# Attention masks added by VectorE with the maximum, and prompt products of probabilities and values in four column quarters

**Profiler page.** How to read it: one execution, slowest core, us unless ns; L and a number is a source line. 1 busy time by engine, 2 the same in 40 slices (tenths; PEclk the granted TensorE clock), 3 DMA queues, 4 the chain that set the end, 5 groups by cost and what they waited for, 6 DMA issues and landing times.

```text
span 1757.7 us, 27924 instructions
## 1 busy us (share of the span) xinstructions
PE 1659.7 (94%) x11000; PEld 1502.4 (85%) x11000; DVE 1016.3 (58%) x1432; ACT 775.7 (44%) x1038; POOL 311.0 (18%) x346
## 2 busy tenths in 40 slices
PE   5999999999989999999999899699999999999990
PEld 5999999999979999988999788578888888888870
DVE  5312412277754333233565423689999899898975
ACT  5222211133333333233311122378777787878860
POOL 0000301000011112211011400023333333333310
PEclk9999999999989999999999999799999999999995
DMA  5312523221323223465843322689999999999967
GB/s 191 125 66 99 182 78 134 82 85 61 110 92 111 87 90 103 132 197 181 300 137 108 112 72 73 245 317 378 378 377 373 373 376 401 390 387 383 389 237 311
DMA packets 124026, 365.70 MB, mean 208 GB/s; under 512 B 20225, under 2 KB 80193, under 8 KB 97714
## 3 DMA queue, kind: packets, MB, share of 16 engines
q1 hardware_dynamic: 103346, 312.77, 48.8%
q0 software_dynamic: 19344, 46.99, 7.3%
q10 hardware_dynamic: 1232, 4.46, 0.7%
HBM read 330.41 MB, written 68.52 MB: 227 GB/s over the span
## 4 chain that ended last, share of the span: by engine, by line
PE 91%; DVE 4%; DMA 3%; ACT 1%; issue 1%; POOL 0%; SPq 0%; DVEq 0%; POOLq 0%; ACTq 0%
PE ps L809 14%; PE ps L811 14%; PE ps L810 14%; PE ps L1211 6%; PE ps L1213 6%; PE ps L1212 6%; PE ps L1234 3%; PE ps L1236 3%; PE ps L1235 3%; PE ps L983 2%; PE ps L1131 2%; PE ps L1133 2%; PE ps L1200 2%; PE ps L1132 2%; PE ps L958 2%; DMA part<-expert_out_scratch 1%
## 5 line engine op out<-in xcount | busy, mean ns | idle before, releaser
L809 PE MATMUL ps<-part,part 128*128 128x256 f32 (+2 forms) x1784 | 556.4, 312 | 12.1 <-DVE part L1842 7.3
L811 PE MATMUL ps<-part,part 128*128 128x256 f32 (+2 forms) x1784 | 543.2, 304 | 0.0
L810 PE MATMUL ps<-part,part 128*128 128x256 f32 (+2 forms) x1784 | 543.0, 304 | 0.0
L2049 DVE TENSOR_TENSOR part<-part,part 128x2048 fp32r<-128x2048 f32 x192 | 438.9, 2292 | 54.4 <-ACT part L1498 49.1
L1498 ACT ACTIVATE part<-part 128x2048 fp32r<-128x2048 f32 x192 | 368.4, 1920 | 123.8 <-PE ps L1213 87.4
L809 PEld LDWEIGHTS ps<-part,part 128*128 128x128 f32 x1784 | 341.7, 192 | 16.6 <-DVE part L1842 9.3
L810 PEld LDWEIGHTS ps<-part,part 128*128 128x128 f32 x1784 | 342.2, 192 | 0.0
L811 PEld LDWEIGHTS ps<-part,part 128*128 128x128 f32 x1784 | 341.6, 191 | 0.0
L1211 PE MATMUL ps<-part,part 128*128 128x512 f32 x512 | 204.1, 399 | 4.5 <-DVE part L2055 3.5
L1213 PE MATMUL ps<-part,part 128*128 128x512 f32 x512 | 200.7, 392 | 0.0
L1212 PE MATMUL ps<-part,part 128*128 128x512 f32 x512 | 200.3, 391 | 0.0
(11 more groups left out here) (247 smaller groups left out, 2120.4 us busy)
## 6 DMA issues: line engine op xcount, KB each, us to landing
part<-w_gate SPq DMA_DIRECT2D x64, 1024.0 KB, 8.2
part<-w_up SPq DMA_DIRECT2D x64, 1024.0 KB, 7.4
part<-w_down SPq DMA_DIRECT2D x64, 1024.0 KB, 7.4
part<-w_in SPq DMA_DIRECT2D x25, 1024.0 KB, 5.2
part<-x_prompt SPq DMA_DIRECT2D x16, 512.0 KB, 3.6
part<-expert_out_scratch SPq DMA_DIRECT2D x8, 1024.0 KB, 10.1
gate_scratch<-part POOLq DMA_DIRECT2D x32, 192.0 KB, 2.8
part<-gate_scratch SPq DMA_DIRECT2D x4, 1088.0 KB, 8.5
```

What stands on the lines that cost most here:

```text
L809: mm(out, lhs[0](k), rhs[0](k), start=(k == 0), stop=False)
L810: mm(out, lhs[0](k), rhs[1](k), start=False, stop=False)
L811: last = mm(out, lhs[1](k), rhs[0](k), start=False, stop=(k == n - 1))
L2049: tt(elo[:, off % NSPL, :], eraw[:, off % NRAW, :], ehi[:, off % NSPL, :].bitcast(F32), ALU.subtract)\
```

**Timings so far.**

| | before |
|---|---|
| time, median of 3 runs | 1757.91 us (1756.33 to 1759.67) |
| profiled execution, its own time | 1759.51 us |
| span of its trace | 1757.7 us |
| TensorE (PE) busy, share of the span | 1659.7 us, 94% |
| VectorE (DVE) busy | 1016.3 us, 58% |
| ScalarE (ACT) busy | 775.7 us, 44% |
| share of PE in the chain that ended last | 91% |

**Reference program.**

```python
# prompt: queries and keys of one dilated sub-sequence, blocks of 128, each block sees itself and the block before
sc = jnp.einsum('bnqrhd,bnkrhd->bnrhqk', qb, kb).astype(jnp.float32) * SCALE
valid = ((dist >= 0) & (dist <= blk))[None] & (key_sub >= 0)
sc = jnp.where(valid[None, :, None, None], sc, NEG_INF)
lse = jax.nn.logsumexp(sc, axis=-1)
p = jnp.exp(sc - lse[..., None]).astype(v.dtype)
o = jnp.einsum('bnrhqk,bnkrhd->bnqrhd', p, vb)
# sample: 8 new positions of each of 8 sequences against cached and new keys
sc = jnp.einsum('bthd,btnhd->bthn', q, kg).astype(jnp.float32) * SCALE
sc = jnp.where(valid[None, :, None, :], sc, NEG_INF)
lse = jax.nn.logsumexp(sc, axis=-1)
p = jnp.exp(sc - lse[..., None]).astype(v_all.dtype)
return jnp.einsum('bthn,btnhd->bthd', p, vg), lse
```

**Change tried.** The identity matmuls that write the masks are gone from the prompt tiles of groups 0 and 1 and from all sample steps; the first score matmul of a bank starts its accumulation. VectorE adds the mask to the scores in PSUM and takes the maximum in the same instruction: four instructions for a prompt tile, one for each head, and one for a sample step. Group 2 of the prompt keeps its mask matmul and its one maximum. Each product of prompt probabilities and values, in all three groups, is written as four products of 32 query columns, each into its own 32 rows of PSUM.

```diff
@@ scores(n), TensorE
-            mask = cbf[:, BPAIR:BPAIR + P] if g == 2 else cbf[:, BPO + (2 - nb) * P:BPO + 2 * P]
-            for b in range(2):
+            mask = cbf[:, BPAIR:BPAIR + P]
+            for b in range(2 if g == 2 else 0):
                 mm(ps[:, 6 + b, 0:2 * nb * P].rearrange("p (h k) -> p h k", k=nb * P), identb,
                    mask.unsqueeze(1).to_broadcast([P, 2, nb * P]), start=True, stop=True)
...
-                        last = mm(out, qa, ka, start=False, stop=True, skip_group_check=True)
+                        last = mm(out, qa, ka, start=(g < 2 and i == 0 and part == 0), stop=True, skip_group_check=True)
@@ pv(n), TensorE
-                    last = mm(ps[:, 3 * (n % 2), HD * head:HD * head + HD], Pt[n % 2][:, nb * sl + kb, :],
-                              vg[n % 2][:, k, HD * head:HD * head + HD], start=(kb == 0), stop=(kb == nb - 1))
+                    for rows in (slice(32 * c, 32 * c + 32) for c in range(4)):
+                        last = mm(ps[rows, 3 * (n % 2), HD * head:HD * head + HD], Pt[n % 2][:, nb * sl + kb, rows],
+                                  vg[n % 2][:, k, HD * head:HD * head + HD], start=(kb == 0), stop=(kb == nb - 1),
+                                  skip_group_check=True)
@@ s_scores(n), TensorE
             for i, (k0, w, out) in enumerate(parts):
-                mm(out, identb, cbf[:, offs[g] + k0:offs[g] + k0 + w], start=(i == 0 or nk == 512), stop=True,
-                   skip_group_check=True)
-            for i, (k0, w, out) in enumerate(parts):
                 for hp in range(2):
...
-                    last = mm(out[64 * hp:64 * hp + 64, :], q, rhs, start=False, stop=True,
+                    last = mm(out[64 * hp:64 * hp + 64, :], q, rhs, start=(i == 0 or nk == 512), stop=True,
                               skip_group_check=True)
@@ prompt_max(n), VectorE
-            own.then_wait(v.tensor_reduce(stat[:, 0, :].rearrange("p (b i) -> p b i", i=2),
-                                          ps[:, 6:8, 0:2 * nk].rearrange("p b (i k) -> p b i k", k=nk), AX.X, ALU.max))
+            if n // NTILE == 2:
+                own.done(v.tensor_reduce(stat[:, 0, :].rearrange("p (b i) -> p b i", i=2),
+                                         ps[:, 6:8, 0:2 * nk].rearrange("p b (i k) -> p b i k", k=nk), AX.X, ALU.max))
+            else:
+                for sl in range(NH):
+                    sc = ps[:, 6 + sl // 2, nk * (sl % 2):nk * (sl % 2) + nk]
+                    own.done(v.tensor_tensor_reduce(sc, sc, cbf[:, BPO + 2 * P - nk:BPO + 2 * P], 1.0, -3.0e38, ALU.add, ALU.max,
+                                                    stat[:, 0, sl:sl + 1]))
+            dve.wait_ge(s("dve_own"), own.n)
@@ sample_max(n), VectorE
-            own.then_wait(v.tensor_reduce(mx1, flat(6)[:, 0:nk + NS], AX.X, ALU.max))
+            sc = flat(6)[:, 0:nk + NS]
+            own.then_wait(v.tensor_tensor_reduce(sc, sc, cbf[:, offs[g]:offs[g] + nk + NS], 1.0, -3.0e38, ALU.add, ALU.max, mx1))
```

More of the change, by code:

```diff
@@ L449, in over_chunks @@
         return [("gu", j, j, expert) for j in range(4)] + [("down", j, 4 + j, expert) for j in range(2)]
+    offs = (BS0, BS1, BS2)
     NGU = 6 * (NWIN - GATES0)
@@ L982, in pv @@
                     k = 0 if g == 2 else 2 - nb + kb
-                    last = mm(ps[:, 3 * (n % 2), HD * head:HD * head + HD], Pt[n % 2][:, nb * sl + kb, :],
-                              vg[n % 2][:, k, HD * head:HD * head + HD], start=(kb == 0), stop=(kb == nb - 1))
+                    for rows in (slice(32 * c, 32 * c + 32) for c in range(4)):
+                        last = mm(ps[rows, 3 * (n % 2), HD * head:HD * head + HD], Pt[n % 2][:, nb * sl + kb, rows],
+                                  vg[n % 2][:, k, HD * head:HD * head + HD], start=(kb == 0), stop=(kb == nb - 1),
+                                  skip_group_check=True)
             last.then_inc(s("attn_pv"), 1)
         NU = NG * NTILE
-        offs = (BS0, BS1, BS2)
         def k_transposes(n):
```

**After the run.** The edit saved 0.89% of the run time.

The changed kernel takes 1742.19 us (median of 4 runs, 1740.4 to 1744.1) against 1758.7 us of the kernel before, timed beside it. The ratio is 0.9911, with a 95% interval of 0.9898 to 0.9923: 13.5 to 18 us faster. The forecast was 1738 us.

A forecast was written before the change was run, and what follows sets the result against it. The prediction took TensorE to bound the merged stage; 5.9 and 1.4 us of prompt masks, 6.2 us of sample masks and 9.5 us of value products sum to 23 us, less some 3 us, giving 1738 us, range 1730 to 1750.

The forecast's parts named there:

- prompt value products: Merged stage: each of 140 products falls from 242 to 174 ns as eight quarter instructions, 9.5 us saved.
- prompt masks: Ahead of prompt scores: removing mask copies saves 5.9 us in eleven two-block tiles, about 1.4 us in five one-block tiles.
- sample masks: Sample steps: removing mask copies of 0.26 us in each of 24 steps saves 6.2 us, perhaps a little more.
- TensorE as the bound: Merged stage: TensorE hardly waits from 540 to 1010 us, so time removed there comes off the end almost in full.
- gross sum: Merged stage: mask copies and cheaper value products together take 23 us from TensorE.
- allowance for what comes back: Merged stage: some 3 us less gain than the 23 us removed from TensorE.
- start-up of the score matmuls: Attention scores: they will carry their own start-up, one of two reasons for expecting some 3 us less.
- tails of the long form: Whole value products: their busy time includes pipelined tails, one of two reasons for expecting some 3 us less.
- VectorE's side: Prompt tiles: additions cost VectorE perhaps 0.6 us more per tile, hidden by a gate unit, so TensorE should not wait.
- feared way to be slower: Prompt tiles: quarters not overlapping cost 11 us, VectorE holdups 24 us, giving near 1779 us; chance of slower 0.05.

**Why the change gave 16 us, and why the forecast of 20 us was a little high.**

**The main cause: TensorE sets the end of the merged stage (from the first attention scores to the last sample step), and 23.8 us of its work left it, of which 8.0 us came back.** The traces show it piece by piece: prompt value products 29.4 to 18.9 us, prompt masks 10.5 to 2.6 us, sample masks 5.4 us to none; against that, longer pieces ahead of narrower ones, and a slower entry. The stage fell from 347.3 to 331.5 us, and the measured time to 0.9911 of what it was (0.9898 to 0.9923). With only the value products cut in quarters the stage lost 7.7 us (the kernel took 1751.9 us), with only the masks moved to VectorE 7.8 us (1752.1 us).

**TensorE as the bound was right.** The forecast rested on the waits of TensorE, which showed none in the attention steps. After the change they still show none there, from 540 us to the merge, and 15.8 us less on TensorE in the stage is 16.7 us less of the span, the rest being small differences outside the stage.

**The gross sum was right, 23 us foreseen and 23.8 measured, partly by luck.** The quarters were costed by the sample products, which already had that form: 174 ns per product. They took 129 ns by starts (1031 ns for 8 products), and whole products 213 ns rather than 242, so that the saving was 84 instead of 68 ns in a two-block tile, 10.4 us in all instead of 9.5. Prompt masks gave 8.0 us instead of 7.3, sample masks 5.4 instead of 6.2. Products and prompt masks gave 0.9 and 0.7 us more than foreseen, sample masks 0.8 us less, so the misses partly cancelled.

**The step that failed is the allowance for what comes back: 3 us foreseen, 8.0 measured.** The forecast named start-up of the score matmuls and tails of the long form. The traces show two things in their place. The larger, 6.0 us, is a cost of about 0.1 us whenever TensorE goes from a 128 x 128 shape to a narrower one; the other 2.0 us come at the entry of the stage (below). The start-up ahead of the scores is among the first, larger than foreseen (3.8 us, prompt and sample); the quarters' own 2.2 us and the entry were not in the forecast. The new quarters add one change of shape to each prompt tile: the transposes ahead of them went from 929 to 1023 ns with two blocks and from 492 to 586 with one, also with the masks left where they were, and not with whole products. The masks, 128 x 128 themselves, had this change inside their own time: without them it lies behind the projection unit (4.26 to 4.37 us) and behind the key transposes (216 to 310 ns with one key block). From key transposes to sample scores a step gained 0.06 us net with one key block, 0.12 with two and 0.22 with four, where the forecast counted 0.26 for each; the 24 steps gave 3.2 us net, not 6.2. With the products moved ahead of the transposes, so that the full shape is left once in a step, the kernel took 1738.3 us, 0.9880 of the kernel before, and the idle time ahead of the quarters went away. The transposes then fell by 0.17 us per tile, more than the 0.09 that the quarters had added; the rest stays open.

The Trainium skill says, in TensorEngine Tiling (Array Packing), Key Properties, that changing the tiling mode, not just the tile, drains TensorE. These traces agree where the full shape is left, 0.09 us each time; from 64 rows to 32 columns (scores to products, 1.09 us of scores either way) they show no such cost.

**Entry of the stage: no gain, where two tiles had masks too.** The scores of the second tile wait for the first tile's exponentials with TensorE idle (4.26 us before, 4.71 us after, between weight loads), and the granted clock is lower around it. The same wait in the profile's list, before and after, counted between matmuls:

```profile
PE ps L943 <- ACT part L1402: 4.1, 1, 4.1
```

```profile
PE ps L959 <- ACT part L1401: 4.5, 1, 4.5
```

The windows from 519 to 536 us, before and after (busy us by engine, then granted clock, DMA share and GB/s):

```profile
519.00:536.00 17.00, 12.93 (x96) 10.62 (x95) 4.56 (x11) 5.66 (x20) 1.10 (x2) 0.90 0.07 27
```

```profile
519.00:536.00 17.00, 12.48 (x98) 11.28 (x100) 4.93 (x28) 5.60 (x19) 1.10 (x2) 0.80 0.12 42
```

After the change a longer part of it ran at the lower level, 1.2 GHz: the first projection unit took 5.60 us instead of 4.27. From the first scores to the second unit it is 16.3 us in both traces. The longer wait belongs to VectorE's additions: it is 4.70 or 4.71 us in the traces of all five kernels that have them and 4.25 or 4.26 in the two that have not. The first unit takes 4.80 to 5.65 us in those five and 4.26 or 4.27 in the two. These are single executions, and how much of the longer stretch at the lower clock belongs to the change is open.

**VectorE's side was right, but for the first two tiles.** The forecast said that a projection unit between two scores hides the longer maximum; between the first two there is none. VectorE's work from scores to the negated maximum grew from 1.50 to 1.91 us in a two-block tile, counted from the start of the maximum (a 256-column addition with maximum 0.46 us, next start 0.38 us later), and from the third tile on TensorE did not wait for it: with the mask matmuls put back beside the additions the kernel took 1750.4 us, against 1751.9 with the mask matmuls and no additions (both with the products in quarters).

**The feared way to be slower did not come, because of the order.** The forecast saw a risk that quarters of one product would not overlap. Side by side they do: 16.1 ns each. With the same instructions ordered so that neighbours share their 32 columns they took 48.6 ns each, and the kernel 1774.3 us, 0.9% slower than before the change. So the overlap makes the gain, not the size: a product of a two-block tile takes 389 ns in four quarters that do not overlap, 213 whole, 129 in four side by side. The Trainium skill, in TensorE: Matmul & The Clock Gate, Why this matters for your kernels, says that products with few weight columns run at the same time when the output of each is put in its own 32 partitions of PSUM, and so in its own column group. The 48.6 against 16.1 ns, a factor of 3.0, agree.

**What to carry to other kernels.**

Where a trace has a form of instruction already, cost the new one by that row, but sum up from start to start of neighbouring pieces, and give each step from a full to a narrower TensorE shape 0.1 us: removing a short full-shape piece ahead of a narrower one gives back that much less (here 0.09 us of masks of 0.16 to 0.54 us). Group pieces of the same shape, so that the full shape is left as seldom as possible; here the order alone was worth 2.8 us of the stage. Cut a product into column quarters only with the four quarters next to each other.

**What the runs showed of the hardware that was not expected.**

- Four float32 products with 32 weight columns each, side by side, take 129 ns where one with 128 columns takes 213 ns, though it has the same arithmetic; ordered so that neighbours share their columns, the four take 389 ns.
- Leaving the 128 x 128 shape cost about 0.09 us ahead of 64-row, 64-column and 32-column weights alike (transposes ahead of the quarters 1023 against 929 ns; units ahead of the scores 4.34 against 4.26 us with whole products; key transposes ahead of the sample scores 310 against 216 ns). Going back cost less: with only the products in quarters the units behind them grew by 0.02 us on average (4.255 to 4.275 or 4.298, others not at all).
- Adding a mask in PSUM and taking the maximum in one VectorE instruction cost 0.46 us with 256 columns and 0.71 us with 520, next to 0.70 us of the plain maximum over 520: the addition is nearly free, and the price is in the number of instructions: up to the negated maximum, four for one cost a two-block tile 0.41 us (1.91 against 1.50), one for one a sample step of 520 columns 0.07 us (0.95 against 0.89).
